# Attention in a hybrid decoder layer: masking of the scores and their row maximum as one VectorE operation

**Trace summary.** One profiled execution on the slowest core, in us unless ns is written; L12 is line 12 of the kernel. 1 busy time (PEld: TensorE's weight loads), 2 busy tenths in 40 slices (PEclk: granted clock), 3 DMA queues, 4 the chain that ended last, 5 costly groups with the idle time before them and its releaser, 6 DMA issues. The chain is left out here.

```text
span 3282.5 us, 60216 instructions
## 1 busy us (share of the span) xinstructions
PE 2925.6 (89%) x23549; PEld 2392.9 (73%) x23550; DVE 1611.6 (49%) x3980; ACT 677.0 (21%) x1457; POOL 291.7 (9%) x467
## 2 busy tenths in 40 slices
PE   6977999978888888795799999999999999999995
PEld 4555544435655656453799999999999999999984
DVE  3424787606566665367344544454444444434321
ACT  2213554412322222121111111111111101110000
POOL 0000000001111101112101110010110110101000
PEclk9986999989999999896899999999999999999998
DMA  4000000010000000441899999998999989877741
GB/s 173 0 2 12 1 1 1 0 51 1 21 2 21 2 21 2 149 159 37 272 305 310 308 303 294 304 314 261 301 296 298 300 262 290 284 240 255 231 127 31
DMA packets 389568, 512.33 MB, mean 156 GB/s; under 512 B 20616, under 2 KB 300840, under 8 KB 389416
## 3 DMA queue, kind: packets, MB, share of 16 engines
q1 hardware_dynamic: 369128, 440.91, 40.7%
q0 software_dynamic: 18848, 64.53, 7.5%
q10 hardware_dynamic: 1440, 4.74, 0.4%
HBM read 472.10 MB, written 38.04 MB: 155 GB/s over the span
## 5 line engine op out<-in xcount | busy, mean ns | idle before, releaser
L517 PE MATMUL x_PU<-x_hT,w 128*128 128x128 f32 (+5 forms) x8192 | 1020.2, 288 | 39.0 <-issue 39.0
L517 PEld LDWEIGHTS x_PU<-x_hT,w 128*128 128x128 f32 x8192 | 1006.6, 193 | 53.6 <-issue 46.5
L563 PE MATMUL x_PY<-x_act_T,x_w 128*128 128x128 f32 (+5 forms) x4096 | 517.4, 285 | 0.0
L563 PEld LDWEIGHTS x_PY<-x_act_T,x_w 128*128 128x128 f32 x4096 | 501.8, 191 | 3.1
L644 ACT ACTIVATE x_sig<-x_glu 128x256 f32<-128x256 f32 x256 | 106.7, 417 | 1350.8 <-DVE x_glu L672 1350.8
L672 DVE TENSOR_SCALAR x_glu<-x_PU,x_bias 128x256 f32<-128x256 f32 x256 | 123.8, 484 | 531.1 <-PE x_PU L517 531.1
L689 DVE TENSOR_SCALAR x_yT<-x_PY,x_bias 128x256 f32<-128x256 f32 x256 | 112.0, 479 | 370.8 <-PE x_PY L563 370.8
L745 POOL DMA_INDIRECT out_rows<-x_ysb,x_idx_out x54 | 87.1, 1613 | 1399.8 <-DVE x_ysb L701 1276.2
L1712 PE MATMUL f_PX<-xnT,f_W 128*128 128x512 f32 x384 | 169.7, 600 | 6.3 <-DMA f_W<-in_w_in 6.3
L1712 PEld LDWEIGHTS f_PX<-xnT,f_W 128*128 128x128 f32 x384 | 73.6, 193 | 99.2 <-issue 92.7
L939 PE MATMUL p_PP<-w_nsa,xnT 128*128 128x512 f32 (+1 forms) x384 | 141.7, 529 | 3.0 <-ACT gates L980 1.5
(11 more groups left out here) (820 smaller groups left out, 3740.8 us busy)
## 6 DMA issues: line engine op xcount, KB each, us to landing
w<-in_moe_w SPq DMA_DIRECT2D x256, 1024.0 KB, 7.6
x_w<-in_moe_w SPq DMA_DIRECT2D x64, 2048.0 KB, 7.7
f_W<-in_w_in SPq DMA_DIRECT2D x12, 512.0 KB
w_nsa<-in_w_in SPq DMA_DIRECT2D x8, 652.0 KB, 13.6
yT<-in_x SPq DMA_DIRECT2D x8, 512.0 KB, 7.6
yT<-in_nsa_cmp_w SPq DMA_DIRECT2D x2, 2048.0 KB, 11.8
wout<-in_w_out SPq DMA_DIRECT2D x8, 512.0 KB, 13.1
x<-in_x ACTq DMA_DIRECT2D x8, 512.0 KB
```

Of the source, the lines that this page charges most:

```text
L517: last = nc.tensor.matmul(PU[:, c % 4, side, 0:N], w1[c // 2][:, k, side, (c % 2) * P:(c % 2 + 1) * P], hT[:, k, 0:N], start=(k == 0), sto ...
L563: last = nc.tensor.matmul(PY[:, pair % 2, c % 2, 0:N], w2[c // 4][:, k, (c % 4) * P:(c % 4 + 1) * P], act_T[:, k, 0:N], start=(k == 0), st ...
```

**Old kernel.**

| what | value |
|---|---|
| median of three runs | 3280.49 us (3274.74 to 3282.73) |
| the profiled execution | 3284.34 us |
| its span | 3282.5 us |
| PE busy in the span | 2925.6 us (89%) |
| DVE busy in the span | 1611.6 us (49%) |
| ACT busy in the span | 677.0 us (21%) |
| mean granted TensorE clock | 0.944 |

**Task.**

```python
def masked_softmax(s, mask):
    s = jnp.where(mask, s.astype(jnp.float32), NEG_INF)
    m = jnp.max(s, axis=-1, keepdims=True)
    e = jnp.exp(s - m) * mask
    d = jnp.sum(e, axis=-1, keepdims=True)
    return e / jnp.where(d > 0, d, 1.0)
```

**Change tried.** In `masked`, each pair of masking and maximum becomes one `tensor_tensor_reduce`, which writes `(scores + mask) * 1/8` to `Sc` and the greatest value of each row, or `LEAST` if that is greater, to `mm`. The mask is now scaled too; masked scores become -1.25e29 instead of -1e30, and their exponentials are 0 as before. The second of the two raises `a_sd`. L1500 waits for `a_sd`, and the wait between the maxima and L1500 is gone.

```diff
+LEAST = -3e38
...
                 dve.wait_ge(q["a_sp"], u + 1)
-                nc.vector.scalar_tensor_tensor(
-                    out=Sc[:, b, 0:keys], in0=PSel[:, 0:2, :].rearrange("p a b -> p (a b)")[:, 0:keys], scalar=SCALE,
-                    in1=pen[:, 0:keys], op0=ALU.mult, op1=ALU.add)
-                nc.vector.scalar_tensor_tensor(out=Sc[:, b, S + lo:KW], in0=PSel[:, 2, lo:3 * P], scalar=SCALE,
-                                               in1=wpen[:, lo:3 * P], op0=ALU.mult, op1=ALU.add).then_inc(q["a_sd"], 1)
+                nc.vector.tensor_tensor_reduce(
+                    out=Sc[:, b, 0:keys], in0=PSel[:, 0:2, :].rearrange("p a b -> p (a b)")[:, 0:keys], in1=pen[:, 0:keys],
+                    scale=SCALE, scalar=LEAST, op0=ALU.add, op1=ALU.max, accum_out=mm[:, b, 0:1])
+                nc.vector.tensor_tensor_reduce(
+                    out=Sc[:, b, S + lo:KW], in0=PSel[:, 2, lo:3 * P], in1=wpen[:, lo:3 * P],
+                    scale=SCALE, scalar=LEAST, op0=ALU.add, op1=ALU.max, accum_out=mm[:, b, 1:2]).then_inc(q["a_sd"], 1)
                 if between is not None:
                     between()
                 dve.wait_ge(q["a_sd"], u + 1)
-                nc.vector.tensor_reduce(mm[:, b, 0:1], Sc[:, b, 0:keys], AX.X, ALU.max)
-                link(nc.vector.tensor_reduce(mm[:, b, 1:2], Sc[:, b, S + lo:KW], AX.X, ALU.max))
                 nc.vector.tensor_scalar(nm[:, b, :], mm[:, b, :], -1.0, None, ALU.mult).then_inc(q["a_m"], 1)
```

**Estimate beforehand.** TensorE was taken to bound the attention stage (343.96 of 374 us busy), VectorE second. Stalls 10.2 − banks 3.5 + clock 4 = 10.7, say 11 us, off 3280.5 gave 3269.5, rounded 3270 us; range 3258 to 3283.

**Outcome.** Change in run time: -0.5%.

| | before | changed |
|---|---|---|
| median of 7 runs | 3277.29 us (3274.74 to 3284.13) | 3264.74 us (3256.55 to 3266.86) |
| span of the profiled execution | 3282.5 us | 3259.8 us |
| attention stage, from the issue of its first load to that of the next stage's | 401.94 us | 382.41 us |
| DVE busy in the span | 1611.6 us | 1539.4 us |
| mean granted clock | 0.944 | 0.947 |

The ratio is 0.995, with a 95% interval of 0.9938 to 0.9961: some 16 us less, 13 to 20. A second timing gave 0.9952 (0.9938 to 0.9966). The change is faster by more than the 0.3% that the measurement resolves.

A forecast was written before the change was run, and what follows sets the result against it.

The forecast's parts named there:

- The combined operation at the masking's price, 1224 ns: VectorE's fused masking and maximum costs what masking alone does at 1024 columns, 1224 ns; the maximum rides along.
- The half-rate rival: Running maximum costs two cycles per element, L1500 no earlier, banks held longer: 17 us slower, 3298 us; chance 0.12.
- The readout at 0.1 us each, 0.2 per head: One 128x1 VectorE instruction behind each fused operation reads out the maximum, taking 0.1 us, 0.2 us per head.
- The maximum 0.6 to 1.4 us earlier, stalls −10.2 us: At L1500 the maximum is ready earlier; 15 TensorE stalls of 11.7 us shrink, direct gain 10.2 us.
- The 14 stalls behind a ScalarE that was busy all along: Of TensorE's 29 waits for exponentials, 14 follow ScalarE's copies and compressed-branch exponentials; a faster VectorE does nothing for them.
- the floor of 0.25 us: In the six latest of 15 stalls, ScalarE's own late work leaves a remainder: 6 × 0.25 off the 11.7 us.
- The banks 0.2 us later, 3.5 us: Scores' PSUM banks are released by the readout, 0.2 us later; TensorE's scores and weight loads wait longer, costing 3.5 us.
- That the missing maxima pay back little here: In a step's first head, compressed-branch normalisation waits for ScalarE's exponentials, so removing maxima does not make the next masking earlier.
- The clock, 4 us with ends at 0 and 8: Four attention-stage clock drops cost 8 us; the second stall of each pair goes, the first stays, so half, 4 us.
- No gain by the count of operations: VectorE's queue keeps four instructions for four, so by the skill's fusing rule no gain, 3280 us.
- The third rival: The wait only moves: bank delay doubles, clock drops stay, ScalarE-bound stalls take over; gain 2 to 8, 3276 us; chance 0.29.
- more comes back: Readout costs 0.09 us, all four clock drops vanish, early stalls shrink: gain about 18 us, 3262 us; chance 0.16.

The follow-up runs named there:

- the held kernel: Against the changed kernel, one additional two-column VectorE operation behind the second fused one raises `a_sd`, releasing the banks later; stage 381.67 us, ratio 0.9923 (0.9905 to 0.9940).

**Why the prediction was right, and where its steps missed.**

The time was: 3270 forecast, 3264.7 measured, inside the range of 3258 to 3283, and faster, as more of its chances said than any other. The mechanism was too: the earlier maximum lets the exponentials and then the transposes go earlier, and the pair of kernels with the maxima ahead of L1500 and behind it shows that it is mainly this (13.5 us of the stage) and little the freed VectorE (2.2). The terms for the readout and the banks were off, and in the profiled stage that for the clock, all of them on the side of too small a gain.

- *The combined operation at the masking's price, 1224 ns*: 1224 measured. The half-rate rival is out; a running maximum does not cost a second cycle with one source in PSUM and one in SBUF. The Trainium skill's warning on scalar-tensor-tensor instructions with two SBUF sources (Vector Engine (DVE) Microarchitecture Reference, Points that are easy to get wrong) wasn't tried here, as its condition didn't arise. In the sum of that rival the window counts as 384 columns in the mean, where 128, 256 and six times 384 give 336; it makes 0.97 us of the 1.0 and changes nothing.
- *The readout at 0.1 us each, 0.2 per head*: missed. It takes 83 ns but starts with, and lies beside, the next operation: 0.75 us from one fused operation to the next where 0.74 was. Its term is 0. ScalarE's readout, from which it was taken, does hold up what follows by 0.09 us.
- *The maximum 0.6 to 1.4 us earlier, stalls −10.2 us*: right. 1.28 us in the head walked through (2.63 to 1.35), −11.8 in all. The 14 stalls behind a ScalarE that was busy all along stayed, as said; the 15 others went whole, and the floor of 0.25 us that was kept for six of them wasn't there.
- *The banks 0.2 us later, 3.5 us*: missed. The release came 0.02 us later and not 0.2, and the expected growth of the wait from 5.2 to 7 didn't come; it stood at 5.2. The price per delay may have been too high too: 0.17 us more, which the held kernel made, costs 1.1 us of stalls, and 2.3 (±2.2) in the executions without their clock, which doesn't exclude the 3 that the step would give. That the missing maxima pay back little here was nearly right. From the step's first masking to its second it is 6.71 us (425.95 to 432.66) where it was 6.87 (430.56 to 437.43), and the stall behind it went from 0.78 to 0.64; what VectorE gains beyond that, it waits for ScalarE in the compressed branch (L1444 behind L1356, 26.5 us for 10.1).
- *The clock, 4 us with ends at 0 and 8*: mis-sized for the stage, 8.5 us in the profile and just outside the upper end; over whole executions, later stages included, 3.1 (±2.4). The reason given, that the first stall of each pair stays and half of the drops with it, doesn't hold, since the drops aren't tied to single stalls.
- *No gain by the count of operations*: the Trainium skill's rule on fusing (VectorE: DVE Perf Modes, Rules for kernel authors) would have had none, with four instructions for four. The third rival, which was to cover this, began at a gain of 2 us. The trace decides against it as a forecast of time: two of the four became 83 ns rows beside other work.

In the stage this made 19.5 us where 10.7 were forecast. By its own sum, then, the prediction came out too small by nearly half; the rival "more comes back" (18 us, chance 0.16) describes the stage better. In the executions the terms for the stalls and the banks, 10.2 − 3.5 = 6.7 us, stand against 12.8 without the clock, and the 4 of the clock against 3.1. The median moved by 12.5 us (16 by the ratio of the runs), less than the profiled stage, and so the number looks better than the sum behind it was. That part of the nearness is luck.

**What to carry to other kernels.**

Count a fused reduction by where its result is waited for, and not by the engine time it frees: here 72 us less of VectorE was worth 2 us of the stage (3.8 ± 3.2 in the executions without their clock), and the place of the same work, ahead of the negated maximum or behind it in 64 heads, was worth 13.5 (6.3 ± 2.9). Place spare work behind the instruction that others wait for: where another engine is the limit, as here, it cost 2.2 us of a stage of 382. And where a stage has a single engine near its limit, compare its length between marks on a queue, with stalls and clock as separate terms; the total of a program eight times as long hides both. Then take the clock out of the executions by the same sum, before a difference between kernels is put down to it: its loss scatters by some us from one to the next.

**What the runs showed of the hardware that was not expected.**

- VectorE's readout of a running maximum (83 ns, 128 of them) starts with the following operation and takes nothing of the queue; ScalarE's readout (0.19 us) delays its follower by 0.09.
- The length of this stage, whose loads lie in its first 10 us, repeats between profiles to 0.05 us (401.94 and 401.89; 382.41 and 382.38), drops of the clock included, while the stages behind it differ by up to 7 us for the same code (2615.9 and 2622.7).
- TensorE with fewer stalls stayed at 1.2 GHz longer: 0.50, 0.50, 0.63 against 0.64, 0.88, 0.78 in three windows of 10 us. In the 30 us ahead of them, where both ran at 0.50, it had been busy for 24.9 us against 24.5. (The busy times in the three windows, 9.9 to 10 us against 7.5 to 9.9, don't compare the streams: the lower clock itself makes the same work take longer, 88 matrix instructions against 109.) A slightly denser stream isn't always granted the higher level sooner.
- Without the time lost to the clock, executions of one kernel agree on three chips: the kernel before needs 3100.0, 3100.2 and 3100.3 us in means of 19, 13 and 23.
